# Convolution, SiLU and sigmoids at the projection's eviction, and eight SSD pieces loaded at once in the mix

**Trace summary.** One profiled execution on the slowest core, in us unless ns is written; L12 is line 12 of the kernel. 1 busy time (PEld: TensorE's weight loads), 2 busy tenths in 40 slices (PEclk: granted clock), 3 DMA queues, 4 the chain that ended last, 5 costly groups with the idle time before them and its releaser, 6 DMA issues. The chain is left out here.

```text
span 4969.2 us, 67121 instructions
## 1 busy us (share of the span) xinstructions
PE 4480.4 (90%) x22876; PEld 3654.2 (74%) x22876; DVE 3526.3 (71%) x7392; ACT 1506.4 (30%) x2678; POOL 2052.4 (41%) x1766
## 2 busy tenths in 40 slices
PE   7999999377699979888389599999999999999999
PEld 6888889244344458666377489999989899889888
DVE  3000000587578633299999599999999999999999
ACT  3111110266467622122188222222222222222221
POOL 4122210220245411044476455555555555555554
PEclk9999999689799989999699799999999999999999
DMA  4222221200412053211057999999999899999998
GB/s 133 85 85 85 83 75 45 65 27 22 180 50 71 20 190 108 88 39 39 28 144 213 357 336 338 331 338 339 336 327 338 322 336 341 330 337 336 328 336 295
DMA packets 377689, 978.57 MB, mean 197 GB/s; under 512 B 31128, under 2 KB 157240, under 8 KB 377400
## 3 DMA queue, kind: packets, MB, share of 16 engines
q0 software_dynamic: 156416, 575.12, 31.6%
q1 hardware_dynamic: 204176, 391.02, 23.2%
q10 hardware_dynamic: 16976, 11.01, 0.7%
HBM read 858.96 MB, written 116.75 MB: 196 GB/s over the span
## 5 line engine op out<-in xcount | busy, mean ns | idle before, releaser
L2501 PE MATMUL e_ph<-e_x,e_u 128*128 128x384 f32 x6144 | 1210.2, 339 | 29.7 <-DVE e_x L2566 15.9
L2501 PEld LDWEIGHTS e_ph<-e_x,e_u 128*128 128x128 f32 x6144 | 1099.0, 189 | 99.8 <-POOL e_u L2474 17.1
L2523 PE MATMUL e_po<-e_v,e_w 128*128 128x512 f32 x3840 | 990.0, 393 | 51.0 <-DVE e_v L2599 40.1
L2523 PEld LDWEIGHTS e_po<-e_v,e_w 128*128 128x128 f32 x3840 | 711.9, 188 | 168.3 <-DVE e_v L2599 40.4
L2481 POOL DMA_INDIRECT e_row<-in_v_exp,expert_tok x512 | 604.7, 1181 | 485.1 <-DVE e_tok L2626 434.5
L2481 POOL DMA_INDIRECT e_row<-in_u_rows,expert_tok x512 | 595.7, 1164 | 498.6 <-DVE e_row L2615 449.2
L321 PE MATMUL proj_acc<-xn,w_tile 128*128 128x512 f32 (+1 forms) x3456 | 678.5, 358 | 4.8 <-POOL w_tile L349 4.8
L2626 DVE SCALAR_TENSOR_TENSOR e_tok<-e_row,e_slot,e_tok 128x1024 f32<-128x1024 f32 x512 | 651.4, 1277 | 9.6 <-DMA e_tok<-h_tok_dram 9.6
L321 PEld LDWEIGHTS proj_acc<-xn,w_tile 128*128 128x128 f32 x3456 | 575.6, 188 | 107.5 <-POOL w_tile L349 5.0
L2615 DVE SCALAR_TENSOR_TENSOR e_row<-e_row,e_tok 128x1024 f32<-128x1024 f32 x512 | 619.9, 1216 | 1.0 <-DMA e_row<-in_u_rows,expert_tok 1.0
L2446 ACT ACTIVATE e_w<-e_act 128x384 fp32r<-128x384 f32 x256 | 134.7, 526 | 1253.2 <-DVE e_act L2580 1253.2
(11 more groups left out here) (327 smaller groups left out, 6225.4 us busy)
## 6 DMA issues: line engine op xcount, KB each, us to landing
e_u_raw<-in_u_exp SPq DMA_DIRECT2D x128, 512.0 KB, 6.8
e_v_raw<-in_v_exp SPq DMA_DIRECT2D x128, 512.0 KB
e_g<-gates_dram SPq DMA_DIRECT2D x128, 384.0 KB, 6.7
gates_dram<-g_out SPq DMA_DIRECT2D x5, 8192.0 KB, 30.4
feat_dram<-proj_out POOLq DMA_DIRECT2D x50, 640.0 KB, 5.7
w_raw<-in_w_feat SPq DMA_DIRECT2D x50, 512.0 KB, 5.3
raw<-feat_dram SPq DMA_DIRECT2D x22, 640.0 KB, 5.8
mx_gate<-feat_dram SPq DMA_DIRECT2D x16, 640.0 KB, 4.0
```

The lines of the kernel that those rows point to most:

```text
L2501: ins = nc.tensor.matmul(ph[q % 2][:, 0:tn], u[b][j][:, kk, :], xs[m][:, kk, t0:t0 + tn], start=(i == 0), stop=(i == 3 * DC - 1))
L2523: ins = nc.tensor.matmul(out, w[b][j][:, blk * P:(blk + 1) * P], v[2 * odd + b][m][:, half * HALF:(half + 1) * HALF], start=(n == 0 and (f ...
```

**Starting point.**

| | before |
|---|---|
| time, median of 3 | 4972.12 us |
| time of the profiled execution | 4970.86 us |
| its span | 4969.2 us |
| PE busy | 4480.4 us (90%) |
| DVE busy | 3526.3 us (71%) |
| ACT busy | 1506.4 us (30%) |
| POOL busy | 2052.4 us (41%) |

**Task.**

```python
def encoder_layer(x, ...):
    xn = rmsnorm(x, norm1_gain)
    proj = xn @ w_in
    z, xBC, dtf, dtb, q, k, v, g_ssd, g_attn = jnp.split(proj, [...], axis=-1)
    y_ssd = ssd_mixer(z, xBC, dtf, dtb, ...) @ w_ssd_proj
    y_attn = diff_attention(q, k, v, ...) @ w_attn_proj
    mixed = jax.nn.sigmoid(g_ssd) * y_ssd + jax.nn.sigmoid(g_attn) * y_attn
    h = x + mixed @ w_out
    return h + peer(rmsnorm(h, norm2_gain), ...)

def ssd_mixer(z, xBC, ...):
    xBC = jax.nn.silu(depthwise_conv_centred(xBC, conv_w, conv_b))   # 5 taps along the tokens
    xs, Bm, Cm = jnp.split(xBC, [...], axis=-1)
    ...                                        # chunked scan in two directions, sum, D skip
    y = y.reshape(b, l, SSD_D_INNER) * jax.nn.silu(z.astype(jnp.float32))
    ...                                        # grouped RMSNorm
```

**Patch.** In `project`, the tiles of z are evicted with SiLU and those of the gates with a sigmoid, all on ScalarE. For the ten tiles of the convolution's input, ScalarE copies the accumulator into a padded buffer (two copies, one for each sequence), VectorE makes the five taps, ScalarE applies SiLU with the bias, and GpSimd stores the result one tile later. The buffers for this lie where the normalized input lay in the opening. In `ssd`, B, C, x and z are loaded as they are to be used; the taps, both kinds of SiLU and the padded buffers are gone, and the step sizes begin as soon as they are loaded. In `mix`, the eight SSD pieces are loaded at once into `mixed`, which the result fills later; the gates are used as loaded.

```diff
 def project(...):
+                def pad_rows(tile):
+                    i, b = divmod(tile, 2)
+                    act.wait_ge(tile_done[b], i + 1)
...
+                    if tile >= CONV0 + 2:
+                        act.wait_ge(conv_done, tile - CONV0 - 1)
+                    for at, t0, n in CONV_AT:
+                        ins = nc.scalar.activation(pad[b][:, at + 2:at + 2 + n], accf[b][:, t0:t0 + n], ACT.Copy)
+                    ins.then_inc(evacuated[b], 1)
+                def silu_rows(tile):
+                    i, b = divmod(tile, 2)
+                    act.wait_ge(conv_done, tile - CONV0 + 1)
+                    act.wait_ge(stored[b], i * 16)
+                    for at, t0, n in CONV_AT:
+                        ins = nc.scalar.activation(out[b][:, t0:t0 + n], conv[b][:, at:at + n], ACT.Silu,
+                                                   bias=cb[:, tile - CONV0:tile - CONV0 + 1])
+                    ins.then_inc(silu_done, 1)
+                def read_out(tile):
+                    i, b = divmod(tile, 2)
+                    if tile < CONV0:
+                        evacuate(i, b, ACT.Silu)
+                    elif tile < CONV1:
+                        pad_rows(tile)
+                        if tile > CONV0:
+                            silu_rows(tile - 1)
+                    elif tile < GATE0:
+                        if b == 0:
+                            evacuate(i, b, ACT.Copy)
+                        if tile == CONV1:
+                            silu_rows(tile - 1)
+                    else:
+                        evacuate(i, b, ACT.Sigmoid)
...
+                for tile in range(CONV0, CONV1):          # VectorE
+                    i, b = divmod(tile, 2)
+                    n = tile - CONV0
+                    dve.wait_ge(evacuated[b], i + 1)
+                    if n >= 2:
+                        dve.wait_ge(silu_done, n - 1)
+                    for k in range(CONV):
+                        from_, wk = pad[b][:, k:k + CONVW], cw[:, n, k:k + 1]
...
+                        ins.then_inc(conv_step if k < CONV - 1 else conv_done, 1)
 def ssd(...):
+                for j, dst in enumerate((bT, cT)):
+                    sp.dma_start(dst[:], feat[row_b + j * P:row_b + (j + 1) * P, :]).then_inc(bc_in, 16)
...
+                sp.wait_ge(act_a, 6 + 2 * TB)
+                sp.wait_ge(dup_in, 64)
+                load_x(1)
                 for q in range(2, QUADS):
-                    for j in range(2):
-                        sp.wait_ge(conv_done, 2 * (q - 1) + j + 1)
-                        load_x(q, j)
+                    sp.wait_ge(y_read, (q - 1) * TB)
+                    load_x(q)
...
-                    if at == SILU_Z_AT:
-                        silu_z(q)
-                    if at == SILU_AT and q + 1 < QUADS:
-                        act.wait_ge(y_read, q * TB)
-                        silu_x(q + 1)
...
-                for j in range(2):
-                    conv(j, 8 + j, dq.link, pa.step)
...
                 for k in range(NS):
                     decay(0, k)
-                    tap(1, k)
                     advance(0, k)
-                tap(1, NS)
-                tap(1, NS + 1)
...
-                    for qn, i in ahead(TAPS_AT, n):
-                        if qn + 1 < QUADS:
-                            tap(qn + 1, i)
 def mix(...):
+                    if k < DC:
+                        sp.dma_start(mixed[:, k, :], rows).then_inc(first_in[k], 16)
+                        return
+                    if k >= DC + 2:
                         sp.wait_ge(src_lo, k - 1)
...
-                    act.wait_ge(gate_in[n % 2], 16 * (n // 2 + 1))
-                    nc.scalar.activation(gate[n % 2][:], gate[n % 2][:], ACT.Sigmoid).then_inc(sig_done, 1)
```

More of the change, by code:

```diff
@@ L34 @@
 DB = TD // P
+PADW = 2 * (CONV - 1) + T
+CONVW = PADW - (CONV - 1)
+CONV_AT = ((0, 0, PROMPT), (PROMPT + 4, PROMPT, SAMPLE))
 LAM_INIT = 0.8 - 0.6 * math.exp(-0.3 * 0)
@@ L107, in project @@
         PASSES = ((0, 0), (0, 1), (1, 0))
-        x_in = [sb(f"x_in{b}", [P, D]) for b in range(2)]
-        x_nrm = [sb(f"x_nrm{b}", [P, D]) for b in range(2)]
+        opening = sb("opening", [P, 2 * (PADW + CONVW)])
+        x_in = [opening[:, b * D:(b + 1) * D] for b in range(2)]
+        x_nrm = [opening[:, (2 + b) * D:(3 + b) * D] for b in range(2)]
+        pad = [opening[:, b * PADW:(b + 1) * PADW] for b in range(2)]
+        conv = [opening[:, 2 * PADW + b * CONVW:2 * PADW + (b + 1) * CONVW] for b in range(2)]
+        cw, cb = sb("cw", [P, CONV_TILES, CONV]), sb("cb", [P, CONV_TILES])
         g1 = sb("g1", [P, DC])
         ms, rt = sb("ms", [P, 2]), sb("rt", [P, 2])
-        xt = [sb(f"xt{q}", [P, 4, P]) for q in range(2)]
+        xt = [opening[:, 4 * D + q * 512:4 * D + (q + 1) * 512].rearrange("p (a b) -> p a b", a=4) for q in range(2)]
         xn = [sb(f"xn{j}", [P, DC, T], FR) for j in range(2)]
@@ L133, in project @@
         stored = [c.software_semaphore(f"p_stored{b}") for b in range(2)]
+        conv_in, halo_done = sem("p_conv_in"), sem("p_halo_done")
+        conv_step, conv_done, silu_done = sem("p_conv_step"), sem("p_conv_done"), sem("p_silu_done")
         HALF = PROJ_TILES // 2
+        CONV0, CONV1, GATE0 = ROW_XBC // P, ROW_Q // P, ROW_GS // P
+        assert CONV0 % 2 == 0 and CONV1 % 2 == 0 and GATE0 % 2 == 0
         thirds = lambda o: o[:, 0:VD].rearrange("p (a b) -> p a b", a=3)
@@ L154, in _ @@
                         sp.dma_start(raw[n][:, 0:D], w_feat[n].rearrange("p c n -> p (c n)")).then_inc(raw_in[n], 16)
+                sp.dma_start(cw[:], conv_w).then_inc(conv_in, 16)
+                sp.dma_start(cb[:], conv_b).then_inc(conv_in, 16)
                 def load_v(k):
@@ L205, in _, with evacuate @@
                 x_part_hi(TB - 1)
[L207 to L211, removed]
+                def evacuate(i, b, func):
+                    act.wait_ge(tile_done[b], i + 1)
+                    act.wait_ge(stored[b], i * 16)
+                    nc.scalar.activation(out[b][:], accf[b][:, 0:T], func).then_inc(evacuated[b], 1)
+                def pad_rows(tile):
+                    i, b = divmod(tile, 2)
+                    act.wait_ge(tile_done[b], i + 1)
+                    if tile == CONV0:
+                        act.wait_ge(halo_done, 1)
+                        act.wait_ge(conv_in, 32)
+                    if tile >= CONV0 + 2:
[6 more added lines that the diff above has]
+                    act.wait_ge(conv_done, tile - CONV0 + 1)
+                    act.wait_ge(stored[b], i * 16)
+                    for at, t0, n in CONV_AT:
+                        ins = nc.scalar.activation(out[b][:, t0:t0 + n], conv[b][:, at:at + n], ACT.Silu,
+                                                   bias=cb[:, tile - CONV0:tile - CONV0 + 1])
+                    ins.then_inc(silu_done, 1)
                 def v_part_hi(k):
@@ L215, in v_part_hi, with tile_parts_hi @@
                     part_hi(n, n % 2, n // 2 + 1, wv[0][:, k, :], VD)
-                def tile_parts_hi(i, loads):
+                def read_out(tile):
[13 more added lines that the diff above has]
+                        evacuate(i, b, ACT.Sigmoid)
+                def tile_parts_hi(i, loads, gated=None):
                     for b in range(2):
@@ L220, in tile_parts_hi @@
                         part_hi(piece_of(2 * i + b), b, loads, whole(w[b][0]))
-                        if b == 0:
-                            evacuate(i - 1)
+                        if gated is None:
+                            read_out(2 * (i - 1) + b)
+                        elif gated:
+                            evacuate(i - 1, b, ACT.Sigmoid)
+                        elif b == 0:
+                            evacuate(i - 1, b, ACT.Copy)
                 for k in range(HV):
@@ L228, in _ @@
                     v_part_hi(k)
-                with act.Fori(2, HALF) as i:
+                for i in range(2, CONV1 // 2 + 2):
                     tile_parts_hi(i, i + 1 + DC // 2)
-                evacuate(HALF - 1)
+                with act.Fori(CONV1 // 2 + 2, GATE0 // 2 + 1) as i:
+                    tile_parts_hi(i, i + 1 + DC // 2, gated=False)
+                with act.Fori(GATE0 // 2 + 1, HALF) as i:
+                    tile_parts_hi(i, i + 1 + DC // 2, gated=True)
+                for b in range(2):
+                    read_out(2 * (HALF - 1) + b)
                 for j in range(TB // 2):
@@ L276, in _ @@
                 x_part_lo(TB - 1)
-                with dve.Fori(0, HALF) as i:
+                dve.wait_ge(conv_in, 32)
+                for tile in range(CONV0, CONV1):
[6 more added lines that the diff above has]
+                        from_, wk = pad[b][:, k:k + CONVW], cw[:, n, k:k + 1]
+                        if k == 0:
+                            ins = nc.vector.tensor_scalar(conv[b][:], from_, wk, None, ALU.mult)
+                        else:
+                            dve.wait_ge(conv_step, n * (CONV - 1) + k)
```

(110 more changed lines are left out.)

88 lines of the change are left out of this document (19 added, 69 removed).

**Predicted.** Limits differ by stage: TensorE in the projection, engine handovers in the SSD scan, VectorE then TensorE in the chunk loop, transfers in the mix. SSD 63 plus mix 12 gives 75 us off 4972, so 4897 us; range 4868 to 4926.

**After the run.** The kernel now needs 1.6% less time.

The changed kernel takes 4889.51 us (median of four runs, 4886.27 to 4894.19) against 4968.07 us (4960.63 to 4979.0) for the kernel before: 78.6 us less, a ratio of 0.9841 with a 95% interval of 0.9819 to 0.9862. Its profiled execution took 4886.27 us.

What follows compares the result with a forecast made beforehand.

Steps and rivals of the forecast that it cites:

- The projection pays nothing: Projection: five taps take 7.2 us and a convolved tile fits under TensorE's 14.0 us per tile; counted 0 us.
- The front of the SSD stage, 38 us: SSD stage before the chunk loop: 22 us from earlier step sizes, 12 from ten scan taps, 4 from x's first SiLU.
- The chunk loop, 25 us: SSD chunk loop: VectorE, the busiest, loses 20 taps of 1.45 us, 29 us of about 210; 25 us counted.
- then TensorE limits at once, so I take 25 of the 29: SSD chunk loop: with VectorE's taps gone, TensorE becomes the limit, so 25 of 29 us are gained.
- The mix, 12 us: Mix: eight pieces queued together end about 10 us sooner; no sigmoid ahead of the next weights gives 2 us.
- The way to the other side, 5007 us: Projection: ScalarE's copies wait on taps, holding TensorE 11 us for each of ten tiles, 110 us back; chance of slower 0.01.
- waits for the later quads' x: SSD stage: TensorE waits at the loads of x for the later quads; a smaller risk, some 10 us.

**Why the prediction was right.**

The forecast was 4897 us, 75 us less than 4972, in a range of 4868 to 4926. Measured were 4889.51 us, 78.6 us less. The main cause is the relief of the SSD stage, 62.1 us of 78.4 in the traces. With thirty taps put back on VectorE, on scratch tiles that nobody waits for, the stage lost 37 us of that again outside the row sums; with the SiLU passes put back on ScalarE the chunk loop alone lost 17 us; with both put back the loop lost 30.5 us of its 34.1.

- **The projection pays nothing: right.** A tile takes TensorE 14.0 us and its taps VectorE 7.2 us, so it was put at 0. The stage ends 0.1 us earlier than before, with TensorE busy 200 of 200 us while VectorE's share went from 10.44 to 71.04. A tile's five taps even became dearer there, 8.2 us (1.95 and four of 1.56) against 7.2 us, and it did not matter.
- **The front of the SSD stage, 38 us: too much, it gave 28.8.** The parts that were named came: 22.9 us from the stage's start to the first row-sum matmul (22 had been put), and 18.7 from the row sums to the first chunk's product (16 had been put, 12 of it for ten taps, which cost 11.6 when put back). What the sum had no term for was TensorE's clock. The row sums took 29.29 us at 1.2 GHz where they had taken 16.53 at 2.4 GHz, and gave back 12.8 us. With twelve matmuls ahead of them whose result nobody reads, in one trace, they took 16.53 us again. With the clock at 2.4 GHz, which two of six traces with this opening show, the front would have given 41.6 us.
- **The chunk loop, 25 us: too little, it gave 34.1.** The step that was off is "then TensorE limits at once, so I take 25 of the 29". TensorE was no fixed limit: its matmuls of the loop took 169.22 us at a mean granted clock of 0.89 before and 161.98 us at 0.95 after. And ScalarE had been set aside as an engine with 70 us of work in 100. In the relieved loop its SiLU passes cost 17.2 us, and with the exponential in their place, which loads no table, nothing; so it is the fourteen table loads, 18.0 us, that count. The taps cost 25.6 us when put back alone, which is the forecast's figure, but only 13.3 us beside the SiLU passes, which cost 4.8 us beside the taps. So the 34.1 us can't be split into one part for each engine.
- **The mix, 12 us: the mechanism right, the size 15.9.** Loading all eight pieces at once gave 9.8 us (10 were put; shown in one execution by going back to two buffers), and the gates without their sigmoid 6.1 us in place of 2.
- **The way to the other side, 5007 us, did not occur.** It needed TensorE to wait for the convolved tiles' copies, 110 us in all. Its wait over all tiles is 5.1 us. Its waits for the later quads' x, put at some 10 us as a smaller risk, are 4.8 us in the chunk loop.

The stage's 62.1 us fell within 1 us of the 63 forecast by luck: the front gave 9 us less than its terms, by the clock, and the loop 9 us more. The total came as close as it did by that, not by every term being right.

**What to carry to other kernels.**

Work that sits on a busy engine in one stage costs nothing in a stage where another engine is busy all the time and that engine is idle; look for such a stage upstream of the one that waits. In a loop of short handovers, don't judge an engine by its busy share: ScalarE was busy for 66% of the loop before, and still its table loads lengthened it. Once the taps were gone, the second function in the loop was worth 17 us and its passes themselves nothing; beside the taps it was worth 5. So put work back in both orders before you say what each part is worth. A saving ahead of short TensorE work can be given back in part by the clock, as 12.8 us were here; read several executions before a difference of 10 us is put down to an edit.

**What the hardware showed that was not expected.**

- The granted clock stayed at 0.50 through 29.3 us of nearly unbroken matmuls in four traces and rose to 1.00 just before them, by 1.8 us or less, in two, with the same program of the opening ahead of them; 12.8 us apart. Eight executions of one kernel fell into two groups, five at a mean clock of 0.955 or 0.956 and three at 0.949 to 0.952, at least 8.9 us apart.
- Fourteen loads of ScalarE's table (1283 ns each) cost the loop 1.22 us each on average where VectorE had no taps, while passes of 1.3 us between the same instructions cost none.
- The same first tap, `tensor_scalar` on 128x1284 floats, took 1946 ns on average in the projection and 887 ns in the SSD stage before. In all ten cases in the projection (1881 to 1956 ns) a `TENSOR_TENSOR` of GpSimd had begun 1.1 to 1.2 us earlier and ended 1.20 to 1.27 us after the tap began; the ten first taps of the kernel before and the twelve put back into the SSD stage in two experiments (1280 wide), 879 to 892 ns, had no GpSimd instruction beside them for more than 0.11 us. That GpSimd's instruction delays the tap was not tried by itself.
- The experts' part, with an unchanged program, spanned 2201.9 to 2222.3 us over eight traces.
